# Two feed-forward columns of the first token group, set between the last heads of the latent attention

**Trace summary.** The page is one execution under the profiler, slowest core; times in us unless marked ns, Lnnn a source line. Parts: engine busy times, 40 slices in busy tenths (PEclk is TensorE's granted clock), DMA queues, the critical chain, the costliest instruction groups (busy, mean ns, idle before and its releaser), DMA issues.

```text
span 1363.7 us, 20877 instructions; the slowest of 8 cores (1354.0 to 1363.7 us)
## 1 busy us (share of the span) xinstructions
PE 1215.1 (89%) x7322; PEld 600.7 (44%) x7322; DVE 526.9 (39%) x1079; ACT 624.0 (46%) x1181; POOL 93.5 (7%) x178
## 2 busy tenths in 40 slices
PE   2599988889989999999899999968788899999995
PEld 1234443333445444444344454424445365555543
DVE  1232575750853343012256212355675511012248
ACT  2254675536765744211146448547496511221132
POOL 1000001000000000000101101101000010000000
PEclk9999999999979999999999999969897999999998
DMA  9839857263667363441557748535403054324313
GB/s 177 172 56 246 168 101 133 35 121 55 111 114 128 60 108 64 83 78 31 85 93 118 134 98 161 95 78 91 79 1 63 1 99 65 61 48 74 64 34 132
DMA packets 38005, 126.62 MB, mean 93 GB/s; under 512 B 7696, under 2 KB 10896, under 8 KB 31376
## 3 DMA queue, kind: packets, MB, share of 16 engines
q0 software_dynamic: 27104, 103.43, 44.7%
q1 hardware_dynamic: 10800, 21.85, 5.3%
HBM read 217.16 MB, written 11.53 MB: 168 GB/s over the span
## 4 chain that ended last, share of the span: by engine, by line
PE 75%; DVE 8%; DMA 6%; ACT 5%; issue 4%; SPq 0%; DVEq 0%; ACTq 0%; POOLq 0%
PE ps L397 36%; PE ps L502 15%; PE ps L465 5%; PE ps L596 4%; PE ps L403 3%; PE ps L392 2%; DVE s_tdve L1412 2%; PE ps L697 2%; DMA s_x<-xp 2%; DMA s_ring<-modw 2%; DVE s_x L1414 1%; PE ps L685 1%; PE ps L716 1%; PE ps L412 1%; PE ps L815 1%
## 5 line engine op out<-in xcount | busy, mean ns | idle before, releaser
L397 PE MATMUL ps<-s_h,s_ring 128*128 128x512 bf16 (+1 forms) x2736 | 566.9, 366 | 11.7 <-ACT s_h L979 6.6
L397 PEld LDWEIGHTS ps<-s_h,s_ring 128*128 128x128 bf16 x2736 | 266.7, 98 | 295.8 <-issue 29.3
L1569 DVE TENSOR_TENSOR s_r<-s_tact,ps 128x512 bf16<-128x512 f32 (+1 forms) x114 | 72.5, 636 | 363.8 <-PE ps L397 335.2
L502 PE MATMUL ps<-s_r,s_ring 128*128 128x512 bf16 (+1 forms) x912 | 187.2, 361 | 4.9 <-DMA s_ring<-w_down 4.3
L1099 ACT ACTIVATE s_tact<-ps 128x512 f32<-128x512 f32 (+1 forms) x132 | 73.8, 560 | 227.4 <-PE ps L397 225.8
L983 ACT ACTIVATE s_m<-ps 128x512 f32<-128x512 f32 (+2 forms) x128 | 70.4, 551 | 149.1 <-PE ps L502 74.4
L502 PEld LDWEIGHTS ps<-s_r,s_ring 128*128 128x128 bf16 x912 | 89.1, 98 | 95.2 <-issue 9.0
L392 PE MATMUL ps<-s_sqr,s_ones 128*128 128x512 bf16 (+1 forms) x200 | 72.5, 400 | 29.4 <-ACT s_sqr L961 28.4
L961 ACT ACTIVATE s_sqr<-s_m 128x512 bf16<-128x512 f32 (+1 forms) x104 | 60.5, 593 | 72.1 <-DVE s_m L1577 65.1
L465 PE MATMUL ps<-s_h,s_ring 128*128 128x512 bf16 (+1 forms) x384 | 89.0, 380 | 2.3 <-ACT s_m L983 1.1
L961 ACT ACTIVATE s_sqr<-s_x 128x512 bf16<-128x512 f32 (+1 forms) x96 | 56.3, 606 | 60.3 <-DVE s_x L1414 36.4
(11 more groups left out here) (125 smaller groups left out, 1069.9 us busy)
## 6 DMA issues: line engine op xcount, KB each, us to landing
s_ring<-w_gu POOLq DMA_DIRECT2D x66, 512.0 KB, 5.9
s_ring<-modw POOLq DMA_DIRECT2D x24, 1024.0 KB, 9.3
s_ring<-w_down POOLq DMA_DIRECT2D x48, 352.0 KB, 4.8
s_ring<-w_in POOLq DMA_DIRECT2D x10, 1024.0 KB, 10.7
s_ring<-w_out POOLq DMA_DIRECT2D x8, 1024.0 KB, 9.2
s_x<-xp SPq DMA_DIRECT2D x2, 2048.0 KB, 24.4
s_ring<-w_q POOLq DMA_DIRECT2D x4, 1024.0 KB, 9.2
yT<-s_x SPq DMA_DIRECT2D x16, 256.0 KB, 2.0
```

What stands on the lines that cost most here:

```text
L397: m = e.matmul(out, wv[:, k, c0:c0 + 128], h[:, k, s0:s0 + W], start=k == 0, stop=k == 7)
L502: m = e.matmul(bk[:, 0:W], wv[:, j, :], hid(l, j, g, W), start=j == 0, stop=j == JH - 1)
L1569: e.tensor_tensor(hid(l, j, g, W), TA[ks][:, 0:W], PS[ku][:, 0:W], ALU.mult).then_inc(*DVE_DONE.mark(("hid", l, g, j), ("free", ku), ("fre ...
```

**Timings so far.**

| what | value |
|---|---|
| median of 3 runs | 1369.76 us (1369.38 to 1375.0) |
| profiled execution, its own time | 1365.43 us |
| its span, slowest core | 1363.7 us (cores 1354.0 to 1363.7) |
| TensorE matmul busy | 1215.1 us, 89% |
| VectorE busy | 526.9 us, 39% |
| ScalarE busy | 624.0 us, 46% |
| chain of work that ended last | TensorE 75%, VectorE 8%, DMA 6%, ScalarE 5%, issue 4% |
| largest line of it | the FFN and projection matmuls (L397), 36% of the span |

**Task.**

```python
def trunk_layer(x, cond, layer, common, mix, ctx_kv):
    mod_w, mod_b, norm_g, w_gu, w_down = common
    m = jax.nn.silu(cond) @ mod_w + mod_b
    sh1, sc1, g1, sh2, sc2, g2 = jnp.split(m[:, None, :], N_MOD, axis=-1)
    h = rms_norm(x, norm_g[0]) * (1 + sc1) + sh1
    ...
        mixed, kv = mixer_window_gqa(h, mix, ctx_kv)
    x = x + g1 * rms_norm(mixed, norm_g[1])
    h = rms_norm(x, norm_g[2]) * (1 + sc2) + sh2
    gate, up = jnp.split(h @ w_gu, 2, axis=-1)
    f = (jax.nn.silu(gate) * up) @ w_down
    x = x + g2 * rms_norm(f, norm_g[3])
    return x, kv
```

**Modification.** Columns 0 and 1 of group 0 move from behind the latent output projection into the latent attention, behind the scores of heads 13 and 15 (i = 12 and 14). In TensorE's program they take PSUM banks 5 and 7. The loop of group 0 that follows has columns 2 to 4, and that of group 1 has all five columns, with four units of `ns` behind each. The ScalarE and VectorE programs get the same order, without a pool argument.

```diff
-        def gate_up(l, j, g):
-            gate(l, j, g, (0, 1, 2, 3, 4, 5))
-            up(l, j, g, (0, 1, 2, 3, 4, 5))
+        def gate_up(l, j, g, pool=(0, 1, 2, 3, 4, 5)):
+            gate(l, j, g, pool)
+            up(l, j, g, pool)
...
             pull(nb, 1 if i >= 11 else 0)
+            if i in (12, 14):
+                gate_up(1, i // 2 - 6, 0, (5, 7))
         pull(na, NORM_UNITS)
...
-        for j in range(4):
+        for j in range(2, 5):
             gate_up(1, j, 0)
             pull(out_s, 1)
             pull(nb, 2)
         pull(nb, NORM_UNITS)
-        for j in range(4):
+        for j in range(5):
             gate_up(1, j, 1)
-            pull(ns, 3)
-        for g in range(2):
-            gate_up(1, 4, g)
-            pull(ns, 5)
+            pull(ns, 4)
         pull(ns, NORM_UNITS)
```

More of the change, by code:

```diff
@@ L1353, in act_program @@
             pull(nb, 1 if i >= 11 else 0)
+            if i in (12, 14):
+                gate_up(1, i // 2 - 6, 0)
         pull(na, NORM_UNITS)
```

**After the run.** The edit cost 0.78% of the run time.

The changed kernel takes 1381.75 us in the median of its five runs, the kernel before 1369.76 us in the median of five beside it; the ratio is 1.0078 with a 95% interval of 1.0051 to 1.0106, so the change costs about 10.7 us (7 to 14.5).

A forecast was written before the change was run, and what follows sets the result against it. TensorE was taken to bound most of the kernel, but to wait for VectorE and ScalarE where the change acts. Terms of -4 +1.3 +2 +2 summed to about +1 us; predicted 1370.5 us, range 1364 to 1376.

The forecast's parts named there:

- -4 (saved by the time the first columns behind the projection begin): Up to the first columns behind the projection: about 4 us of the moved columns' 7.2 saved, less ScalarE's table loads.
- The idle time would be filled in part, and the projection would start some 5 us later.: Last latent heads: two columns, 7.2 us at the high clock, only partly fill 5.4 us idle; first column about 5.5 us.
- A busy TensorE would have the clock up, and the projection would give back 2 us.: Latent output projection: clock already up, so its first blocks, 1.87 us at the low clock, give back about 2 us.
- A table load ahead of group 1's root would cost 1.3 us.: Ahead of group 1's root: one of four more 1.28 us table loads lies on its chain, +1.3 us in the sum.
- Group 1's input would be waited for 3 to 4 us.: Behind the projection: with less of group 0 there, TensorE's 1.19 us wait comes earlier and grows to 3 to 4 us.
- Group 2's norm would wait 8 us where it waited 5.: Group 2's norm, squeezed between four columns instead of five: waits about 8 us where about 5; +2 in the sum.
- Nothing behind group 2's first column would change.: From group 2's first column on: no change; the forecast's whole difference, about +1 us, is reached at that column.

The follow-up runs named there:

- the later order: Kernel before with no column in the attention; behind the projection five columns of group 0, then five of group 1 with four norm units each: ratio 1.0032 (1.0014 to 1.0050).

**Why the prediction was wrong.**

The main cause of the 10.7 us: two columns were taken from behind the latent output projection, where waits and a falling clock take up half of what their removal gives, and put between the last latent heads, where they are paid whole; and the norm of group 2, the latent tokens, was pulled faster than VectorE and ScalarE can deliver it. On a core of the changed kernel the end of the attention (from the 11th of the 16 latent heads on) takes 7.0 us longer (22.5 for 15.6), and the stretch from the first column behind the projection to group 2 takes 0.9 us longer (42.9 for 42.0) although it has 6.9 us of matmuls less. Each half was run by itself: the early columns alone lose about 4.5 us from the attention's end to the end of the core, the new order of columns and norm units alone 5.9, the change with both 9.7.

I forecast 1370.5 us, within 1364 to 1376; it took 1381.75. My sum up to group 2's first column was -4 (saved by the time the first columns behind the projection begin), +1.3 (a table load), +2 (group 1's wait) and +2 (group 2's waits). On core 0 these came out as +0.4, 0, +1.0 and +3.8. Two terms that the sum had at nothing came on top: 3.0 us for matmuls behind the projection at a lower clock, and 1.5 us behind group 2's first column; 9.7 us together. Step by step:

- **The idle time would be filled in part, and the projection would start some 5 us later.** It starts 6.4 to 7.0 us later. I had put the first column at 5.5 us and the second at the high clock; they took 4.97 and 5.31. TensorE's idle time at the attention's end went from 5.4 to 4.8 us only: a wait of 1.9 us was filled, but a new one of 1.1 us for ScalarE came ahead of the second column, and the last one stayed, since heads stand behind the columns in the order of every engine. I had counted a table load only ahead of group 1's root, later on; with Exp in SiLU's place, which takes three loads of 1.28 us out of this stage, the new wait is gone, the second column takes 3.63 us, and the stage is 2.6 us shorter.
- **A busy TensorE would have the clock up, and the projection would give back 2 us.** With the step above, this is where the forecast failed first. The projection took 11.6 to 13.3 us where it took 11.5. TensorE still waits 2.75 and then 0.68 us for the last head right ahead of it; the first block then ran at the high clock, but the next two at half speed or little better (1.84 and 1.73 us on core 0, against 1.04 for the later ones), so that all its matmuls gave back 0.3 us. Then column 2 waits 0.5 to 2.1 us for weights. That wait is not there when columns 0 and 1 also stand in their old place: there the projection takes 11.0 us. With both columns behind the last head the 2.8 us wait was gone, the granted clock 1.00, and the projection took 10.1 to 10.3 us on six cores. So of the 4 us that I counted as saved, nothing was there: the first column behind the projection begins 7.4 us later on core 0, and 6.9 us of columns had gone from behind it.
- **A table load ahead of group 1's root would cost 1.3 us.** It cost nothing: with the two columns computed in the attention and again in their old places, that load is there too, and the stretch behind the projection takes the 42.0 us of before. In the changed kernel the wait for group 1's input is 1.62 us on core 0, and with Exp in SiLU's place, without that load, it is 1.62 to 1.63.
- **Group 1's input would be waited for 3 to 4 us.** The wait is 1.62 us and three of 0.29, 2.5 us, where it was 1.19 and 0.28; the step held, with a smaller size.
- **Group 2's norm would wait 8 us where it waited 5.** That was right: 0.30 + 1.94 + 1.57 + 2.12 + 1.54 + 1.13 = 8.6 us, where 1.59 + 0.29 + 1.83 + 1.12 = 4.8 us had been. The sum took it as 2 us, though, where 8 less 5 is 3. And it left out what a wait costs besides its length. The granted clock behind the projection is 0.92 where it was 1.00, the column between the waits takes 5.99 us for 3.6, and PE busy is 3.0 us longer than the 36.78 us of before less the 6.9 of the two columns. The Trainium skill, in TensorE: Matmul & The Clock Gate, section What's actually happening, says that "the default state is throttled, and activity releases the throttle"; these rows agree in that the clock fell where TensorE had little to do, here behind a chain of waits of at most 1.94 us and not behind one long wait.
- **Nothing behind group 2's first column would change.** It became 1.5 us longer. The first ten microseconds there ran at granted clocks of 0.61 and 0.71 where they had 0.75 and 0.90 (core 0). The two waits right ahead are no longer than before (1.54 and 1.13 us for 1.83 and 1.12), and with the early columns alone the same waits left cores up to 1.7 us apart here, so no cause is shown.

How VectorE paces the norm's units (the steps in which its work is pulled between columns) can be read from its rows, here on the slowest core of the changed kernel, behind group 1's columns:

```profile
1084.04 0.69 DVE L1567 TENSOR_TENSOR s_r<-s_tact,ps 128x512 bf16<-128x512 f32 x1 [1.59 <-ACT s_tact L1098]
1084.64 0.48 DVE L1410 SCALAR_TENSOR_TENSOR s_tdve<-s_m,s_mpar,s_rstd 128x256 f32<-128x256 f32 x1
1085.23 0.42 DVE L1412 TENSOR_TENSOR s_x<-s_x,s_tdve 128x256 f32<-128x256 f32 x1
1085.57 0.48 DVE L1410 SCALAR_TENSOR_TENSOR s_tdve<-s_m,s_mpar,s_rstd 128x256 f32<-128x256 f32 x1
```

A unit of the sum is a scaled product of 0.48 us and an addition of 0.42, some 0.92 us from one unit to the next, and a column's own product takes 0.69. Three units make 3 x 0.92 + 0.69 = 3.45 us, and a column of TensorE is 3.46 from its start to the next one's; four make 4.37. (The 1.59 us for ScalarE ahead of them stand in the kernel before too, 1.60 on core 0.) With four units behind each of six columns where three and then five had been, and every column in its old place, the stretch took 46.9 to 47.3 us for 42.0, with waits of 1.95, 1.65 and 2.12 us at the sums. In that kernel the norm's last units have a column more in front of the first matmul of group 2, and what follows is 2.8 us shorter; in the change they have not. How the 4.8 us of the later order are shared between the counts and the missing column is therefore shown only roughly: the counts alone keep 2.0 us in the end, the order with a column less 5.9.

What stays open: with the counts alone set to four, and with both columns set behind the last head, the whole time is too scattered (95% intervals of 0.991 to 1.008 and 0.988 to 1.007) to say whether they come out level with the kernel before. With the columns behind the last head, the stretches from the attention's end on add up to 0.8 us more, 0.6 to 4.1 over the cores.

**What to carry to other kernels.**

A column that stands beside a norm of another group may be cover, and its price there is not its length: compute it twice, once in the new place, and see whether the time falls when the old one goes. Look for idle time right in front of the waiting instruction: columns set ahead of the chain that the last wait stands for left it as it was (2.75 us for 2.77), columns set right in front of the waiting instruction shortened it and the wait behind it together from 3.45 to 1.23 us. When units of a chain are pulled between matmuls, count the engine that serves the chain: units times its time for one, plus its share of the column, should not exceed the column (3.45 us beside 3.46 here; 4.37 us cost 5 us in the stretch).

**What the hardware showed that I had not expected.**

- Short waits took the clock down. In the changed kernel waits of 0.30, 1.94 and 1.57 us with single matmuls between them were followed by a column of 16 matmuls at 5.99 us, 3.6 at the high clock; the kernel before, with one wait of 1.59 us at this place, keeps 1.00 through the whole stretch. In this stretch 3.0 us were lost by the clock beside 4.8 us of more idle time.
- The same waits need not cost the same. With the early columns alone, waits of 1.83 and 1.12 us at group 2's first column were followed by five microseconds at a granted clock of 0.59 to 0.79 and five at 0.70 to 1.00, by core, and what follows takes 274.4 to 276.2 us.
- A table load did not use the idle time ahead of it. The SiLU loads in the attention began 1.51 and 1.67 us into an idle time of ScalarE that ended with the gate's matmuls, so that the 1.28 us came after the matmuls; 0.81 us of the second load stand on the chain of work that ended last.
